# Second block of a two-block transformer kernel: banded heads' tasks moved up between the projections, pooling moved to GpSimd

**Trace summary.** One profiled execution on the slowest core, in us unless ns is written; L12 is line 12 of the kernel. 1 busy time (PEld: TensorE's weight loads), 2 busy tenths in 40 slices (PEclk: granted clock), 3 DMA queues, 4 the chain that ended last, 5 costly groups with the idle time before them and its releaser, 6 DMA issues.

```text
span 3655.5 us, 39205 instructions
## 1 busy us (share of the span) xinstructions
PE 3515.7 (96%) x14412; PEld 2601.9 (71%) x14412; DVE 1459.8 (40%) x2796; ACT 1367.3 (37%) x2605; POOL 1320.1 (36%) x1016
## 2 busy tenths in 40 slices
PE   8999999999999999999999989988899999789999
PEld 5556776787787755667677778864588886468887
DVE  3432457444324243255644352355422124542212
ACT  2343334533223244333544322345433234543222
POOL 1222333344444322323244534430144443025444
PEclk9999999999999999999999999998999999899999
DMA  4111112233323211112123322210033322013333
GB/s 159 52 67 55 58 64 65 69 98 122 99 95 96 64 52 47 63 55 70 58 77 111 111 81 94 97 64 24 31 110 104 97 95 81 12 41 104 98 98 104
DMA packets 154751, 286.80 MB, mean 78 GB/s; under 512 B 17980, under 2 KB 20061, under 8 KB 154432
## 3 DMA queue, kind: packets, MB, share of 16 engines
q1 hardware_dynamic: 153232, 281.90, 23.9%
q10 hardware_dynamic: 1328, 2.39, 0.2%
HBM read 278.85 MB, written 5.37 MB: 78 GB/s over the span
## 4 chain that ended last, share of the span: by engine, by line
PE 83%; DVE 9%; ACT 5%; issue 2%; POOL 2%; DMA 0%; ACTq 0%; POOLq 0%; DVEq 0%
PE bank L508 23%; PE bank L510 22%; PE bank L509 22%; PE bank L566 3%; DVE work L1425 2%; POOL wl L2035 2%; PE bank L707 2%; PE bank L625 2%; PE bank L575 1%; ACT wh L969 1%; DVE work L1376 1%; PE bank L742 1%; PE bank L756 1%; PE bank L754 1%; PE bank L933 1%
## 5 line engine op out<-in xcount | busy, mean ns | idle before, releaser
L2035 POOL TENSOR_TENSOR wl<-raw,wh 128x512 fp32r<-128x512 f32 x1012 | 1319.9, 1317 | 2323.7 <-ACT wh L969 2100.0
L508 PE MATMUL bank<-Uh,wh 128*128 128x512 f32 x2720 | 1144.4, 421 | 36.5 <-POOL wl L2035 22.3
L510 PE MATMUL bank<-Uh,wl 128*128 128x512 f32 x2720 | 1068.9, 393 | 0.0
L509 PE MATMUL bank<-Ul,wh 128*128 128x512 f32 x2720 | 1067.5, 392 | 0.0
L969 ACT ACTIVATE wh<-raw 128x512 fp32r<-128x512 f32 x1012 | 601.8, 621 | 641.3 <-PE bank L510 621.3
L508 PEld LDWEIGHTS bank<-Uh,wh 128*128 128x128 f32 x2720 | 515.1, 189 | 255.0 <-issue 117.6
L509 PEld LDWEIGHTS bank<-Ul,wh 128*128 128x128 f32 x2720 | 516.3, 190 | 123.0 <-issue 23.0
L510 PEld LDWEIGHTS bank<-Uh,wl 128*128 128x128 f32 x2720 | 514.6, 189 | 112.0
L1376 DVE TENSOR_TENSOR work<-bank,rs 128x512 f32<-128x512 f32 x308 | 212.8, 691 | 895.1 <-PE bank L510 857.8
L508 PE MATMUL bank<-Hh,wh 128*128 128x512 f32 x1258 | 503.1, 400 | 9.0 <-ACT work L1060 5.9
L510 PE MATMUL bank<-Hh,wl 128*128 128x512 f32 x1258 | 490.4, 390 | 0.0
(11 more groups left out here) (206 smaller groups left out, 2841.5 us busy)
## 6 DMA issues: line engine op xcount, KB each, us to landing
raw<-in_units SPq DMA_DIRECT2D x1012, 256.0 KB, 2.8
work<-in_dft SPq DMA_DIRECT2D x6, 512.0 KB, 9.4
xT<-in_xT SPq DMA_DIRECT2D x8, 256.0 KB, 9.2
scratch<-work SPq DMA_DIRECT2D x1, 2048.0 KB, 7.7
out<-xT SPq DMA_DIRECT2D x8, 256.0 KB, 2.9
table<-scratch SPq DMA_DIRECT2D x4, 448.0 KB, 5.1
work<-in_dft SPq DMA_DIRECT2D x2, 640.0 KB, 11.3
scratch<-table SPq DMA_DIRECT2D x1, 1152.0 KB, 5.3
```

The costliest lines, as they stand in the source:

```text
L508: nc.tensor.matmul(out, H, xh, start=k == 0, stop=False)
L509: nc.tensor.matmul(out, H, xl, start=False, stop=False)
L510: mm = nc.tensor.matmul(out, L, xh, start=False, stop=k == x.kt - 1)
L2035: nc.gpsimd.tensor_tensor(g.wl[:, a:a + PK * P], g.raw[:, a:a + PK * P], g.wh[:, a:a + PK * P].bitcast(F32), ALU.subtract).then_inc(g.s_lo, 1)
```

**Old kernel.**

- time, median of 3 runs: 3653.83 us (3651.8 to 3656.82)
- profiled execution: its own time: 3656.83 us
- its span: 3655.5 us
- mean granted TensorE clock: 0.981 of full speed
- busy: TensorE matmul: 3515.7 us (96%)
- busy: VectorE, ScalarE, GpSimd: 1459.8, 1367.3, 1320.1 us (40%, 37%, 36%)
- chain that ended last, by engine: TensorE 83%, VectorE 9%, ScalarE 5%, GpSimd 2%, issue 2%

**Task.**

```python
def second_block(x, ...):
    for l in range(DEPTH):                                   # DEPTH = 2
        h = rms_norm_2(x, attn_norm[l])
        proj = h @ w_in[l]
        q_a, k_a, v_a, u_b, cq_c, ckv_c, kr_c = split(proj)  # widths 384, 128, 128, 256, 256, 128, 32
        out_a = swa_mixer(q_a, k_a, v_a, ...)    # 6 heads of 64, 2 key heads, band of 128 keys, bias, sinks
        out_b = pool_mixer(u_b, pool_w[l], pool_scale[l])
        out_c = mla_mixer(cq_c, ckv_c, kr_c, ...)  # 6 causal heads, queries and keys from latents, rope
        x = x + concat([out_a, out_b, out_c]) @ w_out[l]
        h = rms_norm_2(x, ffn_norm[l])
        x = x + (silu(h @ w_gate[l]) * (h @ w_up[l])) @ w_down[l]

def pool_mixer(u, pool_w, pool_scale):           # windows 2, 4, 8, 16, each on 64 columns
    for g, w in enumerate(POOL_WINDOWS):
        d = (sum of the last w tokens) / count - uf[..., sl]
        outs.append(d @ pool_w[g])
    return concat(outs) * pool_scale

def mla_mixer(c_q, c_kv, k_rope, ...):
    q = rms_norm_2(c_q) @ w_qb                   # 6 heads, 64 nope + 32 rope
    kv = rms_norm_2(c_kv) @ w_kvb                # 6 heads, 64 keys + 64 values
    # RMS norm of each part, rope on the 32, softmax over keys up to the query, times the values
```

**Patch.** In both layers of the second block:

- The projections come in another order: banded keys, first banded queries, banded values, then the rest, the two pooling inputs last.
- The tasks start behind three products and four steps of the fourth. All 24 banded tasks come first, then the 24 latent ones. A table (STEPS) says how many product steps follow each task's scores; others (MEANS, TURNS, VALUES, POOLED) say after which task each chain, transpose and pooling product runs.
- Score tiles use two PSUM banks in place of three, all chains one bank. The scaled probabilities use a ring of 8 (banded, half tiles) or 6 (latent) in place of 4. VectorE scales a task two tasks behind its maximum, not one, and the product with the values comes one task later.
- The running sums of pooling run on GpSimd, ahead of the split of a weight piece, in place of VectorE.

Shown are the order of the stream, the tasks, the tables, TensorE's and VectorE's loops and GpSimd's program; left out are ScalarE's loop, the same tables applied, and which tile holds what.

```diff
@@ -140,16 +140,18 @@
     return out + rest
 
 
+def latents(n):
+    return ([Product("mq", n, s, 2, ("mq", n), 2 * s) for s in range(2)]
+            + [Product("mkv", n, s, 1, ("mkv", n), s) for s in range(3)])
+
+
 def stream2():
     out = []
-    for kind, t in (("u", 0), ("u", 1), ("cq", 0), ("cq", 1), ("ckv", 0), ("kr", 0), ("wk", 0), ("wq", 0),
-                    ("wq", 1), ("wq", 2), ("wv", 0)):
+    for kind, t in (("wk", 0), ("wq", 0), ("wv", 0), ("wq", 1), ("cq", 0), ("cq", 1), ("wq", 2), ("ckv", 0),
+                    ("kr", 0), ("u", 0), ("u", 1)):
         out += one(kind, t)
     for n in range(3):
-        for s in range(2):
-            out.append(Product("mq", n, s, 2, ("mq", n), 2 * s))
-        for s in range(3):
-            out.append(Product("mkv", n, s, 1, ("mkv", n), s))
+        out += latents(n)
     for i, x in enumerate(out):
         x.bank = i % 2
     rest = [x for t in range(KD) for x in one("out2", t)] + feed_forward("f2")
             for hd in range(2):
@@ -363,40 +371,57 @@
                 bias = self.table[:, (n + 3 * hd) * 2 * P:(n + 3 * hd + 1) * 2 * P]
                 for j in range(NT):
                     nk, key0 = (P, 0) if j == 0 else (2 * P, (j - 1) * P)
-                    out.append(Task([self.m(3 + n)[rows, :]], [self.w(4)[rows, :]], j, nk, key0, self.w(20 + 4 * hd, 4),
-                                    4 * n + hd, j == NT - 1, bias=bias[:, 2 * P - nk:2 * P],
-                                    sink=self.v2(i, "sink", n + 3 * hd), slot=hd))
+                    t = len(out)
+                    prob = self.work[:, 16 * S + (t % 8) * 2 * P:16 * S + (t % 8 + 1) * 2 * P]
+                    out.append(Task([self.m(3 + n)[rows, :]], [self.w(4)[rows, :]], j, nk, key0, self.w(20 + 2 * hd, 2),
+                                    2 * n + hd, j == NT - 1, bias=bias[:, 2 * P - nk:2 * P],
+                                    sink=self.v2(i, "sink", n + 3 * hd), slot=hd, prob=prob[:, 0:nk], after=t - 8))
+        for n in range(3):
+            qs, ks, _ = self.pair_tiles(n)
             for hd in range(2):
                 for j in range(NT):
                     nk = (j + 1) * P
                     causal = self.table[:, 5 * S + (3 - j) * P:5 * S + (3 - j) * P + nk]
-                    out.append(Task([self.w(8 + hd)], [self.w(10 + hd)], j, nk, 0, self.w(20 + 4 * hd, 4),
-                                    4 * n + 2 + hd, j == NT - 1, bias=causal, slot=hd))
+                    t, x = len(out), len(out) - 24
+                    prob = self.w((16, 17, 18, 19, 9, 10)[x % 6])
+                    out.append(Task([qs[hd]], [ks[hd]], j, nk, 0, self.w((24, 20)[hd], 4), 6 + 2 * n + hd, j == NT - 1,
+                                    bias=causal, slot=hd, prob=prob[:, 0:nk],
+                                    after=t - 6 if x >= 6 else 17 + 2 * x if x < 4 else -1))
         return out
 
+    def pair_tiles(self, n):
+
+        w, m = self.w, self.m
+        return (((w(14), w(15)), (m(0), m(1)), w(12)), ((w(6), w(7)), (w(8), m(2)), m(6)))[n % 2]
+
@@ -450,11 +475,21 @@
         t -= n
 
 
-ATTN = {"gqa": ((2, 3, 4), (5, 6)), "diff": ((2, 3, 4, 5), (6,)), "pairs": ((2, 3, 4), (5, 6))}
+ATTN = {"gqa": ((2, 3, 4), (5, 6)), "diff": ((2, 3, 4, 5), (6,)), "pairs": ((2, 3), (5, 6))}
 VEC_LANDED = (32, 32, 48, 48)
 NUM, DEN = (4, 6), (5, 7)
-LATENT = (6, 7, 2)
+LATENT = (5, 6, 7)
 WEIGHT_TILES = (19, 20, 0, 1)
+
+
+STEPS = (0,) + (4,) * 15 + (3, 3, 1, 0, 0, 2, 0, 2, 1, 1, 1) + (0,) * 4 + (2, 2, 2, 1) + (0,) * 19
+MEANS = {2: "wq1", 6: "lat", 8: "wq2", 10: "ckv", 12: "kr", 18: "q00", 19: "q10", 21: "k00", 23: "k10", 24: "q01",
+         25: "q11", 27: "k01", 29: "k11", 33: "q02", 34: "q12", 36: "k02", 38: "k12"}
+TURNS = {14: "kr", 20: "q00", 22: "q10", 26: "q01", 28: "q11", 35: "q02", 37: "q12"}
+VALUES = {22: 0, 30: 1, 38: 2}
+POOLED = {21: 0, 23: 1}
+WINDOWED = 24
+KEYS = ("k00", "k10", "k01", "k11", "k02", "k12")
 
@@ -837,110 +872,86 @@
             take(7, s_act, "C", "ln", 1, "last")
             nc.tensor.matmul(bank[7][:, :], c("mean1024"), g.sumsq, start=True, stop=True).then_inc(
                 s_pe, T("mean", 1, "last"))
-        finish_of(i, "u", 0)
+        finish_of(i, "wk", 0)
         norm_mean(i, "mix")
-        chains = {n: g.mixer_chain(i, n) for n in ("ckv", "kr", "wk", "wq0", "wq1", "wq2")}
         beat(i, "X", 0)
+        finish_of(i, "wq", 0)
+        beat(i, "X", 1)
+        mean(i, g.mixer_chain(i, "wk"))
         advance(4)
-        beat(i, "X", 1)
-        finish_of(i, "u", 1)
         beat(i, "X", 2)
-        finish_of(i, "cq", 0)
+        finish_of(i, "wv", 0)
+        mean(i, g.mixer_chain(i, "wq0"))
         beat(i, "X", 3)
+        advance(2)
+        turn_values(i, "wv", w(8), 6, (s_dve, at("V", "ev", i, "wv", 0)))
+        advance(2)
+        beat(i, "X", 4)
 
         def pool(n):
-            pe.wait_ge(s_dve, at("V", "pool", i, n))
+            pe.wait_ge(g.s_pool, at("G", "pool", i, n))
+            pe.wait_ge(g.landed["extra"], 16 * (i + 1))
             take(7, s_dve, "V", "Hm", i, 3 + n)
-            pe.wait_ge(g.landed["extra"], 16 * (i + 1))
...
+        def window_values(k):
+            hd = k.slot
+            for j in range(NT):
+                for m in range(max(j - 1, 0), j + 1):
+                    x = (m + j) * P
+                    mm = nc.tensor.matmul(bank[7][hd * HQ:(hd + 1) * HQ, j * P:(j + 1) * P],
+                                          w(5)[:, m * P + hd * HQ:m * P + (hd + 1) * HQ], k.probT[:, x:x + P],
+                                          start=m == max(j - 1, 0), stop=m == j)
+            return mm
+
...
-            pair, x = divmod(t, 16)
             if t < n:
-                if x == 0:
+                k = tasks[t]
+                if t == 0:
                     pe.wait_ge(s_dve, at("V", "nrm", i, "wk"))
-                    pe.wait_ge(s_dve, at("V", "nrm", i, f"wq{pair}"))
-                if x == 8:
-                    pe.wait_ge(s_dve, at("V", "rope", i, f"q1{pair}"))
-                    pe.wait_ge(s_dve, at("V", "keys", i, f"k1{pair}"))
+                if t < WINDOWED and t % 8 == 0:
+                    pe.wait_ge(s_dve, at("V", "nrm", i, f"wq{t // 8}"))
+                elif t >= WINDOWED and t % 4 == 0:
+                    pair, hd = divmod((t - WINDOWED) // 4, 2)
+                    pe.wait_ge(s_dve, at("V", "rope", i, f"q{hd}{pair}"))
+                    pe.wait_ge(s_dve, at("V", "keys", i, f"k{hd}{pair}"))
                 scores(i, "pairs", tasks, t)
-            if pair < 3:
-                if x == 0:
-                    finish_of(i, "mq", pair, 1)
-                if x == 1:
-                    finish_of(i, "mkv", pair, 2)
-                if x in (2, 3, 5, 6):
-                    mean(i, g.pair_chain(i, pair, {2: "q0", 3: "q1", 5: "k0", 6: "k1"}[x]))
-                if x in (4, 5):
-                    turn_rope(i, g.pair_chain(i, pair, {4: "q0", 5: "q1"}[x]))
-                if x == 7:
-                    turn_values(i, f"l{pair}", w(1), 1, (s_act, at("C", "ev", i, "mkv", pair, 2)))
+            advance(STEPS[t])
+            beat(i, "pairs", t)
+            if 0 <= t - 5 < n and tasks[t - 5].last:
+                k = tasks[t - 5]
+                pe.wait_ge(s_act, at("C", "pT", i, "pairs", t - 5))
+                window = t - 5 < WINDOWED
+                if k.slot == 0:
+                    pe.wait_ge(s_dve, at("V", "vt", i, "wv" if window else f"l{(k.head - 6) // 2}"))
+                    take(7, s_dve, "V", "Hm", i, k.head // 2 if window else 2 + k.head // 2)
+                (window_values(k) if window else latent_values(k)).then_inc(s_pe, T("pv", i, "pairs", k.head))
+            if t in TURNS:
+                turn_rope(i, g.chain_of(i, TURNS[t]))
+            if t in MEANS and MEANS[t] == "lat":
+                pe.wait_ge(s_act, at("C", "sq", i, "lat", 1))
+                take(4, s_act, "C", "ln", i, "lat")
+                for a in range(2):
+                    mm = nc.tensor.matmul(bank[4][:, :], c("mean256"), w(11 + a), start=a == 0, stop=a == 1)
+                mm.then_inc(s_pe, T("mean", i, "lat"))
+            elif t in MEANS:
+                mean(i, g.chain_of(i, MEANS[t]))
+            if t in VALUES:
+                turn_values(i, f"l{VALUES[t]}", g.latent_raw("mkv", 2), 7, (s_act, at("C", "ev", i, "mkv", VALUES[t], 2)))
+            if t in POOLED:
+                pool(POOLED[t])
             if 0 <= t - 3 < n:
...
+                maximum(i, "pairs", tasks, t, None)
+            if t - 1 in MEANS:
+                after_mean(MEANS[t - 1])
+            if t - 1 in TURNS:
+                turned(i, g.chain_of(i, TURNS[t - 1]))
+            if t - 1 in VALUES:
+                values(i, f"l{VALUES[t - 1]}", 7, g.pair_tiles(VALUES[t - 1])[2])
+            if 0 <= t - 2 < n:
+                normalise(i, "pairs", tasks, t - 2, None)
+            beat(i, "pairs", t)
+            if t == 8:
+                for k in range(2):
```

(231 more changed lines are left out.)

75 lines of the change are left out of this document (20 added, 55 removed).

**Outcome.** Run time went down by 1.3%.

The changed kernel took 3606.92 us (median of 4, 3606.7 to 3608.59) against 3655.23 us before: a ratio of 0.987, 95% interval 0.9855 to 0.9886, 48 us less. The prediction said 3609 us.

The account below looks back on a forecast made before the run. Predicted 3609 us, range 3580 to 3640: TensorE bounds the whole span, but VectorE-ScalarE round trips pace the second block's mixers; one mixer's terms sum to 207 us, 22 to 28 us less, taken as 45 us off for two layers.

Parts of the forecast that it names:

- the sum: One mixer of the second block: 10 us norm wait, 20 + 5, 66, 26 and 80 us, 207 us in all.
- TensorE sets the end, but in the mixers the other engines' round trips do: Whole span bound by TensorE; second block's mixer paced by a VectorE-ScalarE round trip, exp waiting 42.2 us for the negated maximum.
- 16 tasks and 60 steps share their time, in 64 to 68 us: First 16 tasks of a mixer: products 40 us plus 24 us of TensorE's task work, about 64 to 68 us.
- The saving from it, 20 us a mixer: First 16 tasks with 60 steps: 88 us before (about 48 plus 40), so sharing time saves about 20 us.
- Scaling two tasks behind saves 4 us a mixer: VectorE's scaling in the mixer's tasks: two tasks behind saves a little more, about 4 us.
- The stages: One mixer: 10 us norm wait and 20 + 5 for 28 steps, then 66, 26 and 80 us.
- The eight rounds from task 16 on: Eight rounds of the mixer's task loop, with 14 product steps, taking 26 us.
- The 30 rounds behind them: Mixer's last 30 rounds: 12 chains, almost no products, bound by VectorE and ScalarE, some 2.7 us each, about 80 us.
- The tasks before: First mixer before the change: tasks from about 2482, 135 us, less 14 us for 21 steps, 2.5 us each.
- Pooling on GpSimd costs nothing: Some 6 and 9 operations of at most 1.3 us, 15 us, come where few weight pieces are asked for; no cost.
- The way to the other side: Chains crowded into rounds 18 to 38, late weight splits: last 38 rounds 0.8 us longer each, 3665 us; chance of slower 0.08.

**Why the sum was right and one of its steps was not.**

The main cause of the 48 us less is twofold, and both parts are measured. (A round is one pass of the task loop. What a run gave back is taken from its ratio to the kernel before, 0.001 being 3.7 us, as the kernel before itself took 3655 to 3658 us from one set of runs to another.) Product steps between the banded tasks fill TensorE's waits: with all 60 steps put ahead of these tasks the kernel took 3635.4 us (ratio 0.9943 to the kernel before, where the changed kernel has 0.987), 27 us of the gain gone. And VectorE takes each chain one round after TensorE and ScalarE started it: with each chain back in its own round, behind the evictions of finished products, the kernel took 3650.7 us (0.9979), 40 us gone; with the scaling put back to one task behind as well, which is VectorE's whole order of before, 3635.8 us (0.9941), 26 us gone. With overlap and order both undone it took 3670.6 us (1.0038), so the rest of the change costs 14 us when neither is there to hide it. The evictions' place was not tried alone; that the chains carry the loss is read from VectorE's waits for their Exp, 8 us in the first mixer of the changed kernel and 62.5 us with the chains back in their own rounds.

- **TensorE sets the end, but in the mixers the other engines' round trips do: right.** TensorE was idle for 26.4 us less of the whole execution, and as many matmuls were busy for 21.8 us less. In the 16 rounds with products it was busy for 66.9 of 67.9 us, at full clock; with the products put first the tasks ran at a mean clock of 0.70.
- **16 tasks and 60 steps share their time, in 64 to 68 us: right, 67.9 us. The saving from it, 20 us a mixer, was too high.** The price of doing the two in turn was put at 88 us. With the products put first it was 84.8 us, 16.9 us more in the first mixer, and the whole kernel gave back 27 us for two mixers, 13 each.
- **Scaling two tasks behind saves 4 us a mixer: wrong, it saves nothing.** With the scaling alone back at one task behind, the kernel took 3605.7 us against 3606.9; the intervals leave room for some 4 us in all, not for 8. The prediction took the exp's wait for the maximum, 42.2 us, as the round trip of the task itself. But that wait was the banded tasks' alone; the latent tasks', in rounds without chains, was 10.4 us. Eight rounds without chains took only 13.7 us, 1.7 us each, and eight with them 31.9 us. The maximum was late because VectorE, which works in order, stood waiting for a chain's Exp (37 us in the first mixer before, 8 us after), and the next tasks' maxima stood behind it. A chain is a mean on TensorE, Ln and Exp on ScalarE, then the scaling on VectorE; in its own round VectorE meets it while ScalarE is still at work. The Trainium skill, PSUM — Partial Sum Buffer, section "Engine vs sequencer instructions", says that the queues of ScalarE, VectorE and GpSimd are strict FIFO; by that rule one wait at the head holds all behind it, and the trace agrees, with 62.5 us of such waits in the first mixer once the chains are back in their own rounds.
- **The order of the chains was no term of the sum: the step that failed.** It was worth as much as the overlap or more: 26 us with VectorE's whole order undone, 40 us with the chains and evictions alone, against 27. That the time came out within 2 us of the forecast is luck: this term was left out on one side, and on the other the overlap was put too high (40 us for both mixers, measured 27), the scaling at 8 us (measured none), and nothing was taken off for what the rest of the change costs (14 us). Part of what the later chains save the change had itself made: with VectorE's order undone, VectorE waited for the chains' Exp 61 us in the first mixer, against 37 us in the kernel before. TensorE now asks for a chain's mean later in the round; whether that is the reason was not tried.
- **The stages.** Expected for the first mixer: 35, 66, 26 and 80 us, 207 in all; measured 31.5, 67.9, 33.3 and 75.3, 208 in all. The eight rounds from task 16 on were given 14 steps and no chain, 2 us plus products each; they hold 11 of those steps and 4 of the 12 latent chains, and took 4.2 us each. The 30 rounds behind them, given all 12 chains, hold 8. Those chains come where few products are left: the same order of VectorE costs nothing in the 16 rounds with products (68.0 against 67.9 us) and 7.7 us in the next eight.
- **The tasks before: misread at the start, to little effect.** They were taken to run from 2482 us; the first exp stands at 2472.8, so they took 144 us and, less their 21 product steps, 2.7 us each and not 2.5.
- **Pooling on GpSimd costs nothing: right.** It gains nothing that shows either: with the sums back on VectorE the kernel took 3609.7 us (0.9869, against 0.987).
- **The way to the other side, crowded chains that eat the gain: half real.** The crowding and the rest cost 14 us with overlap and VectorE's order both undone; what they cost in the changed kernel was not measured. Which part of that is the one bank for the chains, the two score banks or the order of the tasks was not tried. The 3665 us given for this way are themselves short of its own price: 38 rounds of 0.8 us in each of two mixers add 61 us to 3609, which is 3670.

**What to carry to other kernels.**

When a loop of short tasks also carries a chain across three engines, look for the rounds with and without the chain before taking a mean over them; and let the engine that works in order take the chain's result one round after it was asked for, so that the next task's work stands ahead of the wait. Independent matmuls are best put where such waits are left, for they fill them and keep the granted clock up (1.00 in the 16 rounds with products between the tasks, 0.70 in the tasks when the products came first). Depth in one place, as the scaling two tasks behind, gives nothing, and with the chains in their own rounds it even cost time (3650.7 against 3635.8 us).

**What the runs showed of the hardware.**

VectorE's scaling of a 128x256 tile in SBUF took 0.35 us when GpSimd was idle, and over 1.1 us when GpSimd had a split of weights (the first row of each list) or an operation of the pooling (the second) under way. VectorE and GpSimd of the changed kernel, first mixer:

```profile
2487.69 1.14 DVE L1635 TENSOR_SCALAR work<-work,small 128x256 f32<-128x256 f32 x1
...
2492.46 1.39 DVE L1635 TENSOR_SCALAR work<-work,small 128x256 f32<-128x256 f32 x1
...
2501.89 0.35 DVE L1635 TENSOR_SCALAR work<-work,small 128x256 f32<-128x256 f32 x1
```

```profile
2486.12 2.56 POOL L2012 TENSOR_TENSOR wl<-raw,wh 128x512 fp32r<-128x512 f32 x2
...
2492.42 1.28 POOL L2029 TENSOR_TENSOR work<-work 64x512 f32<-64x512 f32 x1
```

The long ones end about when a GpSimd operation does (2488.83 and 2488.68; 2493.85 and 2493.70). VectorE's product of a chain's PSUM tile (L1577) took its usual 0.68 us beside GpSimd, at 2482.26. The Trainium skill, SBUF — State Buffer, section "SBUF: two separate sides", says that the two engines share a port pair, and that VectorE in a two-port mode or with two SBUF inputs, or GpSimd, holds it for a whole instruction; the trace agrees for this form, 1.14 and 1.39 us against 0.35. Moving the sums to GpSimd took 18 operations a mixer off VectorE (2764 in all, against 2800 with the sums put back) and lengthened others there: VectorE's busy time differs by 5.5 us only (1446.4 against 1451.9 us), and the kernel took the same time with them on either engine.
